# Moving the row gathers into the gate/up stage, and new bank and transfer orders for the last pair, in a mixture-of-experts decoder step

## What was changed

The gather for pair i + 2 is put after gate/up unit k = 5 of pair i + 1, where before the gather for pair i + 1 stood between gate/up and down of pair i. Only the gather for pair 1 keeps its place. ScalarE takes the gathered rows after the down products, before the sigmoids. In the last pair the mixing of the pair before stands after k = 1, three of the five totals go to PSUM after k = 4, down writes to banks 0 and 1, and both halves of its product are copied by ScalarE, the lower while the upper is still computed. The last 128 rows of the down weights arrive in two column halves. Several semaphores are merged, and VectorE waits later for the norm's parameters.

```diff
         def finish(i, m, odd, m_next, whole=True, next_whole=True):
-            gather(i + 1, i * 2)
+            if isinstance(i, int) and i == 0:
+                gather(1, 0)
             turn_weights(i, i * 2 + 3)
             turn_act(i, i * 2 + 4)
             down(i, m, odd, {...}, whole)
             if m_next is not None:
-                gate_up(i + 1, m_next, (odd + 1) % PERIOD, {3: lambda: combine(i)}, next_whole)
+                gate_up(i + 1, m_next, (odd + 1) % PERIOD, {3: lambda: combine(i), 5: lambda: gather(i + 2, i * 2 + 2)}, next_whole)
...
         def finish_with_biases(i, m, odd, m_next):
...
-            gather(i + 1, i * 2)
...
-            gate_up(i + 1, m_next, (odd + 1) % PERIOD, {3: lambda: combine(i)}, True)
+            gate_up(i + 1, m_next, (odd + 1) % PERIOD, {3: lambda: combine(i), 5: lambda: gather(i + 2, i * 2 + 2)}, True)
...
+    Y_BANK, SUM_BANK = (0, 1), ((4, 5), (2, 3), (7,))
...
-        def last_down():
-            turn_act(last, 2 * last + 2, (0,))
+        def keep_first():
             pe.wait_ge(S.added, 5 * last + 5)
             keep_sums(0, 0)
             keep_sums(0, 1)
-            pe.wait_ge(S.actT_ready, last * 2 + 1)
             keep_sums(2, 0)
+        def turn_last(a):
+            pe.wait_ge(S.act_ready, last * 4 + 2 * a + 2)
+            pe.wait_ge(*((S.actT_ready, 2 * last + 1) if a else (S.spread_ready, last + 1)))
+            for j in range(4 * a, 4 * a + 4):
+                f = 512 * a
+                ins = turn(bank[6][:, 128 * (j % 4):128 * (j % 4) + 128], up[:, f + j % 4:f + 512:4])
+            ins.then_inc(S.act_turned, 1)
+        def last_down():
+            turn_last(0)
             for v in range(4):
...
                     for half in range(2):
+                        if j == 7:
+                            pe.wait_ge((S.lower_in, half_in[9])[half], 16)
                         for e in range(2):
...
+                        if j == 7 and half == 0:
+                            ins.then_inc(S.lower_done, 1)
...
         def mix_last():
-            pe.wait_ge(S.y_ready, last * 2 + 2)
             for j in (0, 1, 4, 2, 3):
+                pe.wait_ge(S.y_ready, last * 2 + (1 if j == 0 else 2))
...
-        gate_up(last, last // PERIOD, 0, {3: lambda: combine(last - 1), 5: lambda: turn_weights(last, 2 * last + 1)})
+        gate_up(last, last // PERIOD, 0, {1: lambda: combine(last - 1), 4: keep_first, 5: lambda: turn_weights(last, 2 * last + 1)})
...
-        def between_pairs(i):
-            take_gathered(i + 1)
+        take_gathered(1)
+        def between_pairs(i, gathers=True):
             take_weights(i)
             take_turned(i)
             take_slots(i + 1)
             take_down(i)
+            if gathers:
+                take_gathered(i + 2)
...
-        def take_lower():
-            act.wait_ge(S.down_done, PAIRS)
-            copy(ybuf[:, 0:512], bank[4][:, :]).then_inc(S.y_ready, 1)
+        def take_halves():
+            for half in range(2):
+                act.wait_ge(*((S.down_done, PAIRS) if half else (S.lower_done, 1)))
+                copy(ybuf[:, 512 * half:512 * half + 512], bank[Y_BANK[half]][:, :]).then_inc(S.y_ready, 1)
...
-        def take_upper():
-            dve.wait_ge(S.down_done, PAIRS)
-            V.tensor_copy(ybuf[:, 512:1024], bank[5][:, :]).then_inc(S.y_ready, 1)
```

More of the change, by code:

```diff
@@ L210, in build_layer @@
     names = """ident_in consts_in x_in0 x_in1 x_in2 pages_in w_in_landed0 w_in_landed1 w_in_landed2 wout_in0 wout_in1
-        wout_in2 wout_in3 k_landed0 k_landed1 k_landed2 k_landed3 v_landed0 v_landed1 v_landed2 v_landed3 ln1_in
+        wout_in2 wout_in3 k_landed0 k_landed1 k_landed2 k_landed3 v_landed0 v_landed1 v_landed2 v_landed3
         router_in bdn_in ln2_in x_turned xT_even xT_odd projected proj_copied kv_turned vtok_ready kstage_ready
@@ L221, in build_layer @@
         weights_ready comb_turned combT_ready bias_sums bias_added selected parted parts_ready first_slots route_ready unit0 unit1 unit2 unit3 unit4
-        unit5 unit6 unit7 unit8 unit_used first_in att_in blk_in gn_in bias_in bias_used picked gathered xtok_ready
+        unit5 unit6 unit7 unit8 unit_used first_in blk_in gn_in bias_in bias_used picked gathered xtok_ready
         slots_turned xg_ready
@@ L225, in build_layer @@
         y_ready mixed added y_varied y_rooted y_scaled y_centred y_gained y_normed y_done y_moments y_shared
-        sums_whole copies_out
+        sums_whole lower_in lower_done copies_out
         results_out dve_done dve_moe pass_added""".split()
@@ L521, in load_last_pair @@
             src = w_down[0, pair_of(p), 512:1024, :].rearrange("e (p c) n -> p e c n", c=4)
-            for c in range(2):
-                sp.dma_start(dst[:, :, c, :], src[:, :, 2 + c, :]).then_inc(half_in[8 + c], 16)
+            sp.dma_start(dst[:, :, 0, :], src[:, :, 2, :]).then_inc(half_in[8], 16)
+            for half in range(2):
+                h = slice(512 * half, 512 * half + 512)
+                sp.dma_start(dst[:, :, 1, h], src[:, :, 3, h]).then_inc((S.lower_in, half_in[9])[half], 16)
             sp.sem_inc(unit_in[slot_of(0, UNITS - 1)], 16)
@@ L545, in _ @@
         sp.dma_start(hx[64 + E:65 + E, 2, :], ln1_b[0:1, :]).then_inc(S.bdn_in, 16)
-        sp.dma_start(ln_g[:, :], ln1_g[0:1, :].broadcast_to([128, D])).then_inc(S.ln1_in, 16)
+        sp.dma_start(ln_g[:, :], ln1_g[0:1, :].broadcast_to([128, D])).then_inc(S.bdn_in, 16)
         sp.wait_ge(S.msq_done, 8)
@@ L774, in mean_squares @@
             if n == 0:
-                pe.wait_ge(S.blk_in, 32)
+                pe.wait_ge(S.blk_in, 48)
             if n < 4:
@@ L1120, in add_biases @@
                 pe.wait_ge(S.combT_ready, 2)
-                pe.wait_ge(S.bdn_in, 32)
+                pe.wait_ge(S.bdn_in, 48)
             nc.tensor.matmul(bank[j][:, :], combT[:, 128 * t:128 * t + 128], bdn[:, 512 * half:512 * half + 512],
@@ L1329, in keep_sums @@
             if t == 2:
-                return nc.tensor.matmul(bank[7][:, 0:256], ident, acc_s[:, :], start=True, stop=stop)
-            return nc.tensor.matmul(bank[2 * t + half][:, :], ident, acc[:, t, 512 * half:512 * half + 512],
+                return nc.tensor.matmul(bank[SUM_BANK[2][0]][:, 0:256], ident, acc_s[:, :], start=True, stop=stop)
+            return nc.tensor.matmul(bank[SUM_BANK[t][half]][:, :], ident, acc[:, t, 512 * half:512 * half + 512],
                                     start=True, stop=stop)
-        def last_down():
-            turn_act(last, 2 * last + 2, (0,))
+        def keep_first():
             pe.wait_ge(S.added, 5 * last + 5)
@@ L1348, in last_down @@
                     j = 2 * v + c
-                    if v == 3:
-                        pe.wait_ge(half_in[8 + c], 16)
+                    if j == 6:
+                        pe.wait_ge(half_in[8], 16)
                     for half in range(2):
+                        if j == 7:
+                            pe.wait_ge((S.lower_in, half_in[9])[half], 16)
                         for e in range(2):
                             at = 2048 * e + 1024 * c + 512 * half
-                            ins = nc.tensor.matmul(bank[4 + half][64 * e:64 * e + 64, :], actT[:, j, 64 * e:64 * e + 64],
+                            ins = nc.tensor.matmul(bank[Y_BANK[half]][64 * e:64 * e + 64, :], actT[:, j, 64 * e:64 * e + 64],
                                                    w[:, at:at + 512], start=(j == 0), stop=(j == KC - 1))
+                        if j == 7 and half == 0:
+                            ins.then_inc(S.lower_done, 1)
                 if v < 3:
@@ L1358, in last_down @@
                 if v == 0:
-                    turn_act(last, 2 * last + 2, (1,))
+                    turn_last(1)
                     keep_sums(1, 0)
@@ L1365, in mix_last @@
         def mix_last():
-            pe.wait_ge(S.y_ready, last * 2 + 2)
             for j in (0, 1, 4, 2, 3):
                 t, half = divmod(j, 2)
+                pe.wait_ge(S.y_ready, last * 2 + (1 if j == 0 else 2))
                 if t == 2:
-                    ins = mix_samples(bank[7], False)
+                    ins = mix_samples(bank[SUM_BANK[2][0]], False)
                 else:
-                    ins = nc.tensor.matmul(bank[j][:, :], spread[:, 128 * t:128 * t + 128],
+                    ins = nc.tensor.matmul(bank[SUM_BANK[t][half]][:, :], spread[:, 128 * t:128 * t + 128],
                                            ybuf[:, 512 * half:512 * half + 512], start=False, stop=True)
                 ins.then_inc(S.mixed, 1)
-        gate_up(last, last // PERIOD, 0, {3: lambda: combine(last - 1), 5: lambda: turn_weights(last, 2 * last + 1)})
+        gate_up(last, last // PERIOD, 0, {1: lambda: combine(last - 1), 4: keep_first, 5: lambda: turn_weights(last, 2 * last + 1)})
         last_down()
@@ L1425, in _ @@
         act.dma_start(ln_rows[4:8, :], ln1_b.rearrange("a (k p) -> (a k) p", p=256)).then_inc(S.gn_in, 16)
```

(43 more changed lines are left out.)

## The computation

```python
hx = layer_norm(DN_ALPHA * x_all + jnp.matmul(o_cat, w_out), ln1_g, ln1_b)
comb = jnp.sum(one_hot(top_idx, 32) * gates[..., None], axis=1)      # top 4 of 32
for each expert:                                                      # D = 1024
    gu = jnp.matmul(hx, wgu) + bgu                                    # 1024 x 2048
    gate, up = minimum(gu[:, 0::2], 7.), clip(gu[:, 1::2], -7., 7.)
    act = gate * sigmoid(1.702 * gate) * (up + 1.0)
    acc = acc + comb[:, e][:, None] * (jnp.matmul(act, wdn) + bdn)    # 1024 x 1024
hx = layer_norm(DN_ALPHA * hx + acc, ln2_g, ln2_b)
```

## Baseline

| what | value |
|---|---|
| median of three runs | 1141.97 us |
| profiled execution, its own time | 1139.37 us |
| its span | 1137.5 us |
| TensorE matmul busy | 1099.5 us (97%) |
| VectorE busy | 293.1 us (26%) |
| ScalarE busy | 203.6 us (18%) |
| mean from HBM, read and written | 406 GB/s |
| mean granted clock, of full speed | 0.997 |

### Its profile

The page is one execution under the profiler, slowest core; times in us unless marked ns, Lnnn a source line. Parts: engine busy times, 40 slices in busy tenths (PEclk is TensorE's granted clock), DMA queues, the critical chain, the costliest instruction groups (busy, mean ns, idle before and its releaser), DMA issues.

```text
span 1137.5 us, 14116 instructions
## 1 busy us (share of the span) xinstructions
PE 1099.5 (97%) x5468; PEld 463.2 (41%) x5469; DVE 293.1 (26%) x734; ACT 203.6 (18%) x481; POOL 30.0 (3%) x65
## 2 busy tenths in 40 slices
PE   8999999999999999999999999999999999999996
PEld 6876764433333333333333333333333333333331
DVE  1553757530303030212121212120203031303033
ACT  2323412411111120202020202020201111111102
POOL 0110111000000000000000000000000000000001
PEclk9999999999999999999999999999999999999998
DMA  9967878999999999999999999999999999999994
GB/s 361 351 219 248 285 280 336 426 433 407 430 421 430 430 431 430 431 430 429 432 431 432 432 430 432 432 432 429 433 430 432 432 430 432 431 430 430 425 426 160
DMA packets 59172, 454.37 MB, mean 399 GB/s; under 512 B 6467, under 2 KB 19411, under 8 KB 31348
## 3 DMA queue, kind: packets, MB, share of 16 engines
q1 hardware_dynamic: 56642, 440.97, 92.7%
q0 software_dynamic: 1728, 10.75, 2.5%
q10 hardware_dynamic: 754, 1.98, 0.4%
HBM read 450.14 MB, written 11.93 MB: 406 GB/s over the span
## 4 chain that ended last, share of the span: by engine, by line
PE 83%; DMA 13%; ACT 2%; DVE 2%; issue 1%; SPq 0%; DVEq 0%
PE bank L1171 30%; PE bank L1224 19%; DMA ring<-in_w_gate_up 13%; PE bank L732 6%; PE bank L759 6%; PE bank L1055 5%; PE bank L1251 3%; PE bank L762 2%; PE bank L920 2%; PE bank L1051 1%; PE bank L1354 1%; PE bank L1267 1%; PE bank L877 1%; ACT ybuf L1417 1%; ACT actT L1417 1%; PE bank L851 1%
## 5 line engine op out<-in xcount | busy, mean ns | idle before, releaser
L1171 PE MATMUL bank<-ring,xg 128*64 128x512 f32 x2032 | 445.6, 594 | 10.8 <-DMA ring<-in_w_gate_up 10.8
L1171 PEld LDWEIGHTS bank<-ring,xg 128*64 128x64 f32 x2032 | 146.4, 137 | 299.3 <-issue 296.9
L1224 PE MATMUL bank<-ring,actT 128*64 128x512 f32 x960 | 216.2, 597 | 4.2 <-ACT actT L1417 4.2
L2080 DVE TENSOR_TENSOR acc<-acc,bank 128x512 f32<-128x512 f32 x60 | 41.3, 688 | 492.0 <-PE bank L1251 491.8
L1571 ACT ACTIVATE sig<-gate 128x256 f32<-128x256 f32 x64 | 26.5, 416 | 530.1 <-DVE gate L2062 530.1
L1224 PEld LDWEIGHTS bank<-ring,actT 128*64 128x64 f32 x960 | 67.3, 137 | 120.0 <-issue 115.3
L2062 DVE TENSOR_SCALAR gate<-bank 128x256 f32<-128x256 f32 x64 | 26.8, 419 | 186.8 <-PE bank L1171 186.8
L759 PE MATMUL bank<-xT,wblk 128*128 128x288 f32 x256 | 65.4, 409 | 0.3 <-DVE xT L1670 0.3
L1562 ACT ACTIVATE xg<-bank,small 128x128 f32<-128x128 f32 x128 | 48.0, 457 | 97.0 <-PE bank L732 96.9
L1055 PE MATMUL bank<-hx,pick 128*128 128x512 f32 x128 | 59.2, 605 | 0.0
L1417 ACT ACTIVATE ybuf<-bank 128x512 f32<-128x512 f32 x63 | 36.0, 596 | 126.7 <-PE bank L1224 87.4
(11 more groups left out here) (247 smaller groups left out, 672.3 us busy)
## 6 DMA issues: line engine op xcount, KB each, us to landing
ring<-in_w_gate_up SPq DMA_DIRECT2D x127, 2048.0 KB, 26.5
ring<-in_w_down SPq DMA_DIRECT2D x63, 2048.0 KB, 28.0
wblk<-in_w_in SPq DMA_DIRECT2D x11, 1024.0 KB, 8.7
kring<-in_cache_k_moba SPq DMA_DIRECT2D x16, 256.0 KB, 7.5
vring<-in_cache_v_moba SPq DMA_DIRECT2D x16, 256.0 KB, 7.2
out<-in_state_k_win POOLq DMA_DIRECT2D x8, 512.0 KB, 5.2
out<-in_state_v_win POOLq DMA_DIRECT2D x8, 512.0 KB, 6.1
kring<-in_state_k_win SPq DMA_DIRECT2D x16, 256.0 KB, 5.3
```

Source lines behind the costliest of these rows:

```text
L1171: ins = nc.tensor.matmul(bank[n][64 * e:64 * e + 64, :], xg[:, k, 64 * e:64 * e + 64], w[e][:, 512 * n:512 * n + 512], start=False, stop=( ...
L1224: ins = nc.tensor.matmul(bank[4 + half][64 * e:64 * e + 64, :], actT[:, j, 64 * e:64 * e + 64], w[e][:, at:at + 512], start=(j == 0), stop ...
L2080: V.tensor_tensor(o, o, new, ALU.add).then_inc(S.added, 1)
```

## Expected

TensorE's time per pair was taken to set the pace in most of the expert stage. Fourteen pairs lose 29.4 us, less up to 8.8 of waits: 1142 + 20.6 + 0.1, about 1162 us, range 1151 to 1168.

## Measured

New time over old: 1.0238, so slower.

| what | before | after |
|---|---|---|
| median | 1142.20 us, 4 runs (1140.39 to 1142.90) | 1168.24 us, 4 runs (1166.61 to 1173.54) |
| profiled execution, its own time | 1139.37 us | 1166.61 us |
| its span | 1137.5 us | 1164.7 us |
| mean granted clock, of full speed | 0.997 | 0.990; in the four runs 0.982 to 0.990 |

The changed kernel is slower, by a ratio of 1.0238 (95% interval 1.0202 to 1.0275).

The account below looks back on a forecast made before the run.

Parts of the forecast that it names:

- A pair was said to cost 2.1 us more: Pairs 1 to 14: gather 4.6 us inside gate/up plus 4.5 us to down, against 7.0 us; 29.4 us in all.
- VectorE's chain, hidden before and bare after: Between gate/up and down: activations complete 3.8 us after gate/up, so TensorE idles until then once the gather is gone.
- The waits for weights: Expert stage from 700 us on: a later TensorE finds gate/up weights landed, so up to 8.8 us of waits go.
- The clock was taken to stay as it was: Whole kernel: the prediction's sum, 1142 + 20.6 + 0.1 us, holds no term for the granted clock.
- The last pair was said to lose 0.9 us and the closing part to gain 0.8: Last pair: totals take 2.3 us inside gate/up, down starts 1.4 us sooner; at the end mixing's 0.80 us wait goes.
- The column halves of the last transfer: Last transfer of down weights: its halves free nothing, as TensorE comes to them late; no time given.
- The strongest way to the other side: Expert stage: gathers fall into waits for weights, only the closing part counts, about 1138 us; chance of faster 0.10.

## Afterwards

### Why the prediction was right about the gathers and missed the clock

The main cause: the gathers' old place, between gate/up and down, was time in which TensorE had nothing else to do. VectorE needs until 3.5 to 3.8 us after gate/up to finish the activations, and the gather, 4.7 us long, filled that time. Moved into gate/up, the gather is paid in full there, and TensorE waits for the activations, 32.0 us in all where it had waited 0.8. These waits come as two short gaps in each pair, and behind some of them the granted clock fell, which cost 7 to 9 us more. With the gathers alone put back the kernel took 1141.17 us; with the gathers alone moved in the old kernel it took 1166.02 us, and the whole change took 1168.24 us.

- **A pair was said to cost 2.1 us more (gather 4.6 inside gate/up, then 4.5 to down, against 7.0).** Measured: gate/up longer by 4.84 us, then 4.20 to 4.56 us to down where the clock did not fall, and pairs 1 to 6 longer by 2.0 to 2.2 us. The cost is right; in most pairs it is so because two small errors cancel, the gather read 0.2 us too short and the time to down, taken from pair 14, 0.3 us too long.
- **The cause was said to be VectorE's chain, hidden before and bare after.** Shown from both sides: with one of VectorE's four operations per quarter of gate/up left out, the clip of `up`, the changed kernel took 1141.92 us, 26 us less, and the old one 1140.69 us against 1141.43, next to nothing less. The Trainium skill, "VectorE: DVE Perf Modes", § Rules for kernel authors, advises to keep the number of chained operations low. By that rule the shorter chain is worth its time; the traces agree only where an engine waits for the chain: 1.27 us a pair in the new order, 0.0 in the old.
- **The waits for weights were said to give back up to 8.8 us.** Too small. The 8.8 us were summed from 700 us on, and the list of waits for the whole expert stage has 10.8. Nor does such a list hold all that late weights cost. These are the starts of gate/up and of the gather behind it, in pairs 2 and 12 of the kernel before:

```profile
324.47 1.14 PE L1267 MATMUL bank<-bias_rows,sel 32*128 32x512 f32 x8
...
357.70 1.13 PE L1051 MATMUL bank<-hx,pick 32*128 32x512 f32 x4
```

```profile
892.04 1.14 PE L1267 MATMUL bank<-bias_rows,sel 32*128 32x512 f32 x8
...
927.88 1.13 PE L1051 MATMUL bank<-hx,pick 32*128 32x512 f32 x4
```

  Gate/up took 33.2 us where nothing was late and 35.8 us where weights were. Pairs 8 to 12 each lost some 2.6 us in this way, 13 us in all, and in the changed kernel none did. At full clock the moved gathers so cost 14 x 2.1 - 13 = about 16 us, and not 20.6.
- **The clock was taken to stay as it was.** This is the step that failed: the sum has no term for it and gives no reason to leave it out. The granted clock fell to its lower level (1.2 GHz) at the two gaps in some pairs: sixteen products of down took 6.16 us instead of 3.65 in pair 7 and 6.15 in pair 12, and pair 8 had a shorter fall (4.83 us). With the gaps filled by unused products the changed kernel took 1158.96 us with a clock of 0.997 in each run, against 0.982 to 0.990 without them. The falls are worth 7 to 9 us. The two misses, in the waits for weights and in the clock, cancel in part: the forecast of 1162 us (its terms add up to 1162.7) was 6 us short, and its range ended 0.24 us below the median. Of the 27.2 us between the two traces, 16.7 lie in pairs 1 to 14 at full clock, 7.3 in the three falls, 2.55 ahead of the expert stage and 0.6 in the last pair and the closing part. The Trainium skill, "TensorE: Matmul & The Clock Gate", § A second HAM failure mode: psum-queue depth-cycling, tells of a kernel whose short idle times between groups of products set the clock swinging between its two levels. The trace agrees for some of the pairs: gaps of 1.19 and 0.97 us stand at the fall in pair 7, and gaps of the same size in other pairs have none.
- **The last pair was said to lose 0.9 us and the closing part to gain 0.8.** In the kernel with the gathers put back, gate/up of the last pair took 36.49 us instead of 33.99, down came 1.3 us sooner after it, and the mixing's 0.80 us of wait was gone; from the start of the last pair to the end, 70.66 us instead of 70.36. Right to 0.2 us in sum: nothing is won. The early totals are the same work in another place, and where they stood TensorE now waits 0.78 us for ScalarE's copy.
- **The column halves of the last transfer were said to free nothing.** No wait for them shows in the trace, but they were not tried by themselves.
- **The strongest way to the other side was that the gathers fall into waits for weights and cost nothing.** It came about in pairs 8 to 12 alone: with the gathers moved and the gaps filled these five took 294.0 us, and 296.6 in the kernel before. In the other nine no weights had been late, and each lost 2 us or more.

The expert stage began 2.55 us later in the changed kernel's trace. The first 32 products of the projection took 10.13 us there instead of 8.00, and this too is the clock: single ones of them took 0.69 us until 13.7 us and 0.41 us after that, the same ratio of 1.7 as between slow and quick products of down, and the first record of the full clock stands at 14.0 us, in the trace of the kernel before at 8.1. With the gaps filled they took 10.29 us; in the other traces, which have moved gathers, merged semaphores, both or neither, they took 8.00. So it goes neither with the semaphores nor with the gathers. What stays open is why the clock rose later in two executions, and why it fell behind some of the gaps and not behind others of the same size.

### What to carry to other kernels

Before work is moved away from between a producer stage and its consumer, read what the other engines do in that time: if their chain would still be running once the work is gone, the work was filling a wait. Moving it costs its full time at the new place (4.84 us a pair here) and gives back only what lay behind the end of that chain (2.8 us). Count the waits that a later consumer gives back by the length of the stage with and without them, not by the list of waits. Ask whether a new short gap on TensorE will also cost its clock, and read how long the products right behind the gap take.

### What the runs showed of the hardware

At two gaps of about 1 us, with four transposes between them, the granted clock fell to its lower level for part of the sixteen products that follow, in 3 of 14 such places in the changed kernel's trace and in 4 of 14 in that of the kernel with the gathers alone moved. The other places, with gaps of the same size (1.12 and 1.05 us in pair 2), show full speed. With a product of 128 x 512 in each gap, which leaves at most 0.35 us of it, the clock was 0.997 in four runs of four: TensorE did more and the kernel ended sooner. At gaps of 0.18 and 0.71 us no slow stretch of down showed in the one trace that has them.
